# Slots and gates in another order, and the norms' results turned by DMAs, in a decoder layer on eight cores

### What is the reference?

```python
h = layer_norm(ALPHA * h + 0.5 * swiglu(h, w_up, w_down), g, b)     # first and last
```

```python
qa, ka, va, qr, kr, vr, gr, ga, gb = split(x @ w_in)
A = window_attention(qa, ka, va)                # 8 heads of 64, window 128, blocks of 128 tokens
R = head_group_norm(retention(rotary(qr), rotary(kr), vr)) * silu(gr)
h = layer_norm(ALPHA * h + (sigmoid(ga) * (A @ w_ao) + sigmoid(gb) * (R @ w_ro)) @ w_o, g, b)
```

### Which lines change?

The program still computes the same. What moves:

- The turning of the two norms' results: SP issues a transposing DMA from `hb` to `hT` right after the store of the tile; `pe_hT` and `act_hT` are gone. Who waited for the eviction waits for the DMA's semaphore (`t_hT`), `hb`'s next use too.
- Start: three units ahead of the setup products on PE and ACT.
- Slots: the order on PE, ACT, DVE and POOL; `qk` is doubled; the sampled projection stands ahead of slot 0 (`SMP_SLOT` = 0); `act_oa` and `act_on` of a block come one slot later, `act_rT` in the middle of the exponentials; in the state slots one product stands ahead of line 928's projection and three behind it.
- Gates: `WO_AT`, sixteen mixed units, three to an output product, a buffer of its own for group 4's `mT` (where the caches lay), the loads of `wo` and of the two caches at other gates on POOL, and `act_hb` only after 512 further columns of gates or units.

```diff
-NINT = 8
+NINT = 16
...
-WO_AT = [10, 12, 13, 15, 17, 19, 21, 23, 26, 29, 31, 34, 37, 39]
+WO_AT = [11, 13, 15, 17, 19, 21, 23, 26, 29, 31, 34, 37, 39]
...
-SMP_SLOT = 2
+SMP_SLOT = 0
...
-        qk = Z.alloc("qk", [128, 8, 128], BF16)
+        qk = [Z.alloc("qk", [128, 8, 128], BF16) for _ in range(2)]
...
+        mT += [mT[0], mT[1], at(A0 + 36864, "mT", [128, 8, GROUPS[4][1]], BF16)]
...
+                if stage < 2:
+
+                    g, lc = place(t)
+                    e.wait_ge(sem("a_hb"), ln_no(stage, i) + 1)
+                    e.dma_start_transpose(out=hT[g][:, :, lc:lc + n], in_=hb[0:n]).then_inc(sem("t_hT"), 16)
...
-            if g >= 2 and dt == 0:
+            if g in (2, 3) and dt == 0:
                 e.wait_ge(sem("p_wo"), TILES_OF[g - 2][-1] + 1)
...
-                        e.wait_ge(sem("st_vn"), 16)
-                        e.wait_ge(sem("ld_vw"), 16)
-                        e.dma_start(out=vwn[0:1, :, :], in_=vws[:, 127:128, :].rearrange("b r c -> r b c")).then_inc(sem("ld_vw"), 16)
+                    if i == 4:
+                        pool_r(e, 15)
+                    if i == 6:
...
                         e.dma_start(out=wo[:].rearrange("p a b -> p (a b)"), in_=wo_d).then_inc(sem("ld_wo"), 16)
+                    if i == 8:
+
+                        e.dma_start(out=kwT[:], in_=ckT).then_inc(sem("ld_kw"), 16)
+                        e.dma_start(out=vwn[:], in_=cvr).then_inc(sem("ld_vw"), 16)
+                    if i == 14:
+
+                        e.wait_ge(sem("ld_vw"), 16)
+                        e.dma_start(out=vwn[0:1, :, :], in_=vws[:, 127:128, :].rearrange("b r c -> r b c")).then_inc(sem("ld_vw"), 16)
...
-            u = 0
-            while done < NT:
-                for _ in range(2):
-                    o.append(("up", u))
-                    u += 1
-                o.append(("hT", done - 1))
-                o.append(("wo", done))
-                done += 1
-            for _ in range(2):
+            for u in range(3 * (NT - done) + 4):
                 o.append(("up", u))
-                u += 1
+                if u % 3 == 2 and done < NT:
+                    o.append(("hT", done - 1))
+                    o.append(("wo", done))
+                    done += 1
...
-                    e.wait_ge(sem("a_hT"), NT + TILES_OF[g][-1] + 1)
+                    e.wait_ge(sem("t_hT"), 16 * (NT + TILES_OF[g][-1] + 1))
...
-                if f == 0 and i:
-                    pe_hT(e, 1, i - 1, 6 + (i - 1) % 2)
...
-                e.wait_ge(sem("p_hT"), k)
+                e.wait_ge(sem("t_hT"), 16 * k)
             e.copy(out=hb[0:n], in_=xr(stage, i)[0:n]).then_inc(sem("a_hb"), 1)
...
-                        act_hb(e, 1, late)
-                        late = None
+                        wait -= GROUPS[GORD[i][0]][1]
+                        if wait <= 0:
+                            act_hb(e, 1, late)
+                            late = None
...
             for s in range(16):
                 dve_E(e, s, own)
+                dve_rot(e, s)
                 if s >= 1:
                     dve_scm(e, s - 1)
                     dve_S(e, s - 1)
-                dve_rot(e, s)
-                if s >= 1:
                     dve_PT(e, s - 1)
```

More of the change, by code:

```diff
@@ L752, in pe_unit @@
             ins.then_inc(sem("p_up"), 1)
[L754 to L759, removed]
-                e.wait_ge(sem("a_hT"), k - 1 if stage == 1 else k)
-            for kc in range(8):
-                ins = e.transpose(out=psT16[bank][:, kc * 128:kc * 128 + n], in_=hb[0:n, kc * 128:(kc + 1) * 128], identity=identb[0:n, 0:n])
-            ins.then_inc(sem("p_hT"), 1)
         def pe_down(e, f):
@@ L865, in pe_qkT @@
             for i in range(8):
[L866 removed]
+                ins = e.transpose(out=psT16[5][:, i * 128:(i + 1) * 128], in_=qk[k % 2][:, i, :], identity=identb[:])
             ins.then_inc(sem("p_qkT"), 1)
@@ L1074, in pe_prog @@
         def pe_prog(e):
+            for u in range(3):
+                pe_unit(e, 0, u)
             e.wait_ge(sem("ld_set"), 16 * 7)
@@ L1149, in pe_prog @@
                     pe_wo(e, i)
-                elif what == "hT":
-                    pe_hT(e, 2, i, 6)
-                else:
+                elif what == "up":
                     pe_unit(e, 1, i)
@@ L1172, in act_hb @@
             if k:
-                e.wait_ge(sem("p_hT"), k)
+                e.wait_ge(sem("t_hT"), 16 * k)
             e.copy(out=hb[0:n], in_=xr(stage, i)[0:n]).then_inc(sem("a_hb"), 1)
-        def act_hT(e, stage, i, bank):
-            t = ln_tiles(stage)[i]
-            n, c0 = geom(t)
-            g, lc = place(t)
-            e.wait_ge(sem("p_hT"), ln_no(stage, i) + 1)
-            e.copy(out=hT[g][:, :, lc:lc + n], in_=psT16[bank].rearrange("p (a b) -> p a b", b=128)[:, :, 0:n]).then_inc(sem("a_hT"), 1)
         def act_ct(e, n):
@@ L1212, in act_exp @@
             for h in range(8):
+                if h == 4 and s >= 2:
+                    act_rT(e, s - 2, 4)
                 e.activation(out=E[s % 2][:, h, :], in_=E[s % 2][:, h, :], func=AF.Exp, bias=sm[:, 1, h:h + 1], accum_out=sm[:, 2, h:h + 1])
@@ L1259, in act_prog @@
         def act_prog(e):
+            for u in range(3):
+                act_unit(e, 0, u)
             e.wait_ge(sem("set_p"), 1)
@@ L1264, in act_prog @@
             e.copy(out=biasx[:], in_=ps[:, 7, 0:128]).then_inc(sem("set_done"), 1)
-            for u in range(NU):
+            for u in range(3, NU):
                 act_unit(e, 0, u)
@@ L1271, in act_prog @@
                 act_hb(e, 0, i)
-                if i:
-                    act_hT(e, 0, i - 1, 6 + (i - 1) % 2)
-            act_hT(e, 0, NT - 2, 6 + (NT - 2) % 2)
             nct = 0
-            for n in range(4):
+            for n in range(5):
                 if n == 3:
                     act_hb(e, 0, NT - 1)
+                    e.wait_ge(sem("p_smp"), 1)
+                    e.copy(out=smp[:].rearrange("p a b -> p (a b)"), in_=ps[:, 7, :]).then_inc(sem("a_smp"), 1)
+                    e.wait_ge(sem("p_kvs"), 1)
+                    e.copy(out=kvs[:], in_=ps[0:NS, 0, 0:256]).then_inc(sem("a_kvs"), 1)
                 act_ct(e, nct)
                 nct += 1
-            act_hT(e, 0, NT - 1, 6 + (NT - 1) % 2)
-            act_ct(e, nct)
-            nct += 1
             for s in range(16):
                 act_E(e, s)
+                if s >= 2:
+                    act_oa(e, s - 2)
+                    act_on(e, s - 2)
                 if s >= 1:
@@ L1349, in act_prog @@
                 elif what == "wo":
-                    late = i
+                    late, wait = i, 512
                 elif what == "hT":
@@ L1354, in act_prog @@
                         late = None
-                    act_hT(e, 1, i, 6)
-                else:
+                elif what == "up":
                     act_unit(e, 1, i)
                     if late is not None:
-                        act_hb(e, 1, late)
-                        late = None
+                        wait -= 256
+                        if wait <= 0:
+                            act_hb(e, 1, late)
+                            late = None
             for u in range(NINT, NU):
```

118 lines of the change are left out of this document (55 added, 63 removed).

### What does the profiler show before the change?

The page is one execution under the profiler, slowest core; times in us unless marked ns, Lnnn a source line. Parts: engine busy times, 40 slices in busy tenths (PEclk is TensorE's granted clock), DMA queues, the critical chain, the costliest instruction groups (busy, mean ns, idle before and its releaser), DMA issues.

```text
span 1645.3 us, 23200 instructions; the slowest of 8 cores (1628.4 to 1645.3 us)
## 1 busy us (share of the span) xinstructions
PE 1483.0 (90%) x8351; PEld 782.1 (48%) x8351; DVE 677.6 (41%) x1165; ACT 400.7 (24%) x925; POOL 283.8 (17%) x308
## 2 busy tenths in 40 slices
PE   4999999999999777877887989887899999999996
PEld 2555555544444333444443434554365555554442
DVE  0222222245555566665542455544422222225554
ACT  1111111111224555554342222222211111110000
POOL 2000001011111232222232222221010111101111
PEclk9999999999999788887788999998999999999998
DMA  9393335022494000000129211223154555332331
GB/s 154 58 148 58 58 58 84 28 79 90 125 188 115 7 6 6 6 16 29 50 58 194 60 65 65 77 65 104 51 98 90 113 109 112 91 111 92 112 110 61
DMA packets 45808, 131.68 MB, mean 80 GB/s; under 512 B 5496, under 2 KB 9344, under 8 KB 44896
## 3 DMA queue, kind: packets, MB, share of 16 engines
q0 software_dynamic: 16448, 54.05, 21.0%
q1 hardware_dynamic: 29248, 76.14, 14.2%
HBM read 154.20 MB, written 32.09 MB: 113 GB/s over the span
## 4 chain that ended last, share of the span: by engine, by line
PE 78%; DVE 9%; ACT 4%; issue 4%; DMA 3%; POOL 0%; DVEq 0%; SPq 0%; ACTq 0%; POOLq 0%
PE ps L750 37%; PE ps L780 20%; PE ps L928 4%; PE ps L1041 4%; PE ps L819 2%; PE ps L1010 2%; PE ps L1005 2%; DVE xm L1414 2%; DVE xm L1411 1%; ACT on L1226 1%; PE ps L1021 1%; PE ps L762 1%; DMA Jm<-cset 1%; DMA vwn<-cvr 1%; PE ps L1026 1%
## 5 line engine op out<-in xcount | busy, mean ns | idle before, releaser
L750 PE MATMUL ps<-hT,wup 128*128 128x512 bf16 (+2 forms) x3520 | 617.2, 338 | 0.0
L750 PEld LDWEIGHTS ps<-hT,wup 128*128 128x128 bf16 x3520 | 344.6, 98 | 271.8 <-issue 3.3
L780 PE MATMUL ps<-wdn,actT 128*128 128x512 bf16 (+1 forms) x1496 | 325.9, 379 | 2.5 <-DVE actT L1385 2.5
L1385 DVE TENSOR_TENSOR actT<-sg,ps 128x512 bf16<-128x512 f32 (+2 forms) x220 | 128.5, 584 | 465.1 <-ACT sg L1166 465.1
L1166 ACT ACTIVATE sg<-ps 128x512 f32<-128x512 f32 (+2 forms) x220 | 113.3, 515 | 497.9 <-PE ps L750 494.4
L780 PEld LDWEIGHTS ps<-wdn,actT 128*128 128x128 bf16 (+1 forms) x1496 | 144.7, 97 | 176.6 <-issue 3.9
L570 POOL TENSOR_TENSOR mvt<-mvt,cst 128x1 f32<-128x1 f32 x51 | 58.9, 1155 | 502.1 <-DVE mvt L1403 502.1
L1396 DVE SCALAR_TENSOR_TENSOR xr<-ps,xr 128x1024 f32<-128x1024 f32 (+1 forms) x34 | 41.6, 1224 | 136.3 <-PE ps L780 136.3
L1010 PE MATMUL ps<-hT,gw 128*128 128x512 bf16 (+2 forms) x320 | 67.6, 359 | 11.6 <-ACT tb L1257 11.6
L1005 PE MATMUL ps<-hT,gw 128*128 128x512 bf16 (+2 forms) x320 | 65.0, 349 | 13.9 <-ACT ta L1253 13.5
L928 PE MATMUL ps<-w1b,hT 128*128 128x512 bf16 x256 | 74.7, 457 | 0.0
(11 more groups left out here) (180 smaller groups left out, 1338.6 us busy)
## 6 DMA issues: line engine op xcount, KB each, us to landing
wup<-f1u POOLq DMA_DIRECT2D x22, 512.0 KB, 7.2
wup<-f2u POOLq DMA_DIRECT2D x22, 512.0 KB, 6.6
xr<-xp SPq DMA_DIRECT2D x16, 512.0 KB, 4.0
res<-xr SPq DMA_DIRECT2D x16, 512.0 KB, 3.0
xm<-res SPq DMA_DIRECT2D x16, 512.0 KB, 3.2
res<-xm SPq DMA_DIRECT2D x16, 512.0 KB, 2.6
xr<-res SPq DMA_DIRECT2D x16, 512.0 KB, 3.6
yp<-xr SPq DMA_DIRECT2D x16, 512.0 KB, 2.6
```

The source lines that it names most:

```text
L750: ins = e.matmul(ps[:, b + half, 0:n], lhsT=wup[(j + 2) % 6][:, kc, half, :], rhs=hT[g][:, kc, :], start=(kc == 0), stop=(kc == 7))
L780: ins = e.matmul(ps[0:n, 2 * (i % 3) + dh, :], lhsT=actT[g][:, j, lc:lc + n], rhs=wdn[:, j, dh * 512:(dh + 1) * 512], start=(j == 0), stop ...
L1385: e.tensor_tensor(out=actT[g][:, j, :], in0=sg[u % 3][:, 0:n], in1=ps[:, 2 * pair_of(f, u) + 1, 0:n], op=ALU.mult).then_inc(sem("d_act"), 1)
```

### What were the times without the change?

| | us |
|---|---|
| median of three runs (1643.04 to 1645.19) | 1643.91 |
| profiled execution, its own time | 1647.02 |
| profiled execution, span of the slowest core | 1645.3 |

### What was predicted before the run?

Feed-forward stages were dense on TensorE; a chain across engines set the mixer slots, and PE's waits cost time in the gates. Gains of 2.9 (start, prologue), 70 (slots) and 60 (gates), 133 us, gave 1511 us, range 1485 to 1535.

### Faster or slower?

The edit saved 6.0% of the run time.

| | before | predicted | after |
|---|---|---|---|
| median, us | 1644.6 | 1511 | 1546.5 |
| ratio to before | | 0.919 | 0.940 (95% interval 0.938 to 0.942) |
| span of the profiled run, slowest core | 1645.3 | 1512 | 1544.0 |
| fourth unit starts | 35.4 | 31.1 | 31.2 |
| first scores (slot 0) | 516.3 | 513.4 | 537.6 |

The change saves 101 us of the span where 133 were forecast. Of the 32 that are missing, 24 lie ahead of slot 0, 11 in the slots, and the part behind the slots came out 3 better. One of the four executions of the changed kernel took 1598.7 us with four of its cores at a lower granted clock; the medians in this document count such executions, the ratios do not.

A forecast was written before the change was run, and what follows sets the result against it.

The forecast's parts named there:

- slower slots: Mixer slots, first rival: PE stays at the lower granted clock, 3 us more in ten slots, 1541 us; chance 0.20.
- Start: Kernel start: three units ahead of the setup products; the fourth unit starts at 31.1 instead of 35.4, 4.3 us gained.
- First down product and the prologue: Ahead of slot 0: sixteen transposes leave PE, 7.2 us; first scores at 513.4 instead of 516.3, 2.9 gained, start included.
- five microseconds of wait for the sixteenth at the sampled projection: Ahead of slot 0: allowance for transposes queueing behind stores while weights load; 5 us, ends 0 and 25.
- L: Landing time of one transposing DMA, shown by no row; taken as 4.3 us, ends 2.7 and 15.4.
- ACT's `hb` waiting for the transpose of the tile before: Named sign that the forecast is wrong: ACT's `hb` held by the previous tile's transposing DMA; no size given.
- PE's long stand: Named sign that the forecast is wrong: PE standing long at the sampled projection ahead of slot 0.
- Slots, the bound: Mixer slots: DVE becomes the bound at 14.3 us a slot, ten such slots 143 us.
- Slots, second and third qa/ka products: Slots 4 and 8 to 11: extra products wait for a bank or an eviction, 9.5 us in all.
- State slots: Slots 12 to 15: third product's load comes late and PE idles before the projection; 21.5 us each, 84 for four.
- Gates: Gates and first units of the second feed-forward: waits and seventeen transposes go, 73.6 us less 13 given back, net 60.
- the transposes become the pace: Prologue and gates, second rival: single-buffered `hb` costs L + 1.5 per tile; 1559 us at L = 10.7; chance 0.11.

The follow-up runs named there:

- the kernel with PE's transposes: The changed kernel with tiles 9 to 15 of the first norm turned by TensorE and evicted by ScalarE, the others by DMA: 1516.6 us, ratio 0.923.
- the run without DMAs: The changed kernel with its orders kept but all transposes of both norms back on TensorE with ScalarE's evictions, no transposing DMA: 1532.1 us, ratio 0.932.

### Why was the prediction right or wrong?

- **Direction and stages.** The stages with idle engines were the ones that gained, and those that were dense did not move. The time lies between 1483 and 1566, 35 us above the value. It is outside the forecast's own 1485 to 1535 (0.56) and in the 1535 to 1555 that the prediction put down to slower slots (0.20). That it falls there is luck: 24 of the us were lost ahead of the slots, by the mechanism whose case began at 1555.
- **Start.** Right: 31.20 for 31.1.
- **First down product and the prologue: the step that failed.** The down product ended at 494.4 (493.5 forecast). What failed is the term "five microseconds of wait for the sixteenth at the sampled projection are my allowance (ends 0 and 25)": PE stood 27.0 us (10.64 and 16.36), and at the qa/ka products. Around these waits the five products took 12.5 us instead of 8.7; the sampled projection took 2.7 instead of 5.2. Against the kernel with PE's transposes the first scores came 27.5 us later (537.6 against 510.1). Behind the term stands the upper end of L, 15.4 us, taken from a store under the weight loads. The row was the right place but the wrong kind: in the changed kernel a store of 512 KB from that stretch landed in 28.8 us and the transpose of 256 KB in 49.4. That its 256-byte packets are the reason is likely, not shown. Nor did the sum see that the plain DMAs would be slowed in turn, above all the reload of `xr` (32.5 us) that PE's first wait hangs on. Of the signs that the prediction named, "ACT's `hb` waiting for the transpose of the tile before" came; PE's long stand came one step ahead of the sampled projection. The case had 0.11.
- **L elsewhere.** 4.3 taken, 3.3 measured. The estimate of 10.5 us from the Trainium skill's page "VectorE: DVE Perf Modes", section "The three transpose paths", is contradicted outside the loads by the 3.3. Its page "Advanced Engine Details and Errata", section "X-Bar Transpose (TRN2)", says that such DMAs run as fast as plain ones. Outside the loads the trace comes near that (a plain load of the same 256 KB, `stR`, lands in 2.6); beside the weight loads it does not hold.
- **Slots, the bound.** Right in kind: DVE, 13.92 us for 14.3, at a clock of 1.00, shown by one operation more on either engine.
- **Slots, second and third qa/ka products.** Mechanism right, size too small: 9.5 forecast, 15.8 measured (slots 4 and 8 to 11 take 85.4, less five of 13.92). I priced only the wait for the bank; but the rotary projection stands behind it, and DVE, the bound, then idles for that, 3.5 us in slot 8.
- **State slots.** Mechanism right. 84 were forecast, 91.5 measured on the slowest core, but 84.7 to 91.5 on the eight, so the size was met on some of them. The wait for the third product's load is there (2.2 us each), and so is PE's idle time ahead of the projection. Behind it sixteen matmuls took 5.3 to 6.4 us in three of the four slots of the slowest core; on core 5, with 84.7 us, in one of the four, and 3.6 in the others.
- **Gates.** Right: 63 for 60, the waits of the earlier trace rows gone, 4.5 for 5 us ahead of unit 16. The run with `hb` early shows that the 512 columns carry the part on `ta`, the run without DMAs that some 7 to 12 us hang on the transposes.
- **The rivals.** The second ("the transposes become the pace") came true, but only for the tiles under the weight loads: in the gates one tile has some 12 us and its transpose takes 3.2. The first, slots at a lower clock, did not.

### What carries over to other kernels?

Before a DMA of many small packets takes over from an engine, look at what else the DMA queues carry at that moment. A transfer of the same or more bytes is no bound for its landing there (15.4 us for the store, 49.4 for the transpose), and neither is an estimate from the other queue's packet size (10 us worked out, 18.3 measured). A transfer that is off the path everywhere else can be the path where weights load; there either keep the engine's version or load the weights in smaller packets. And a wait that delays the producer of the bounding engine can cost more than its own length: 2.1 us ahead of the second product of slot 4 went with a slot of 18.1 us, which with that product in another bank took 14.15.

### What was not expected of the hardware?

From 460 to 490 us, with PE busy throughout, the windows of the changed kernel, of the one with PE's transposes, and of the one with small packets (the last two columns are the DMA engines' share and GB/s):

```profile
460.00:490.00 30.00, 30.00 (x141) 13.58 (x140) 7.60 (x9) 0.00 (x0) 3.92 (x4) 1.00 1.22 42
```

```profile
460.00:490.00 30.00, 29.84 (x155) 14.34 (x157) 16.22 (x22) 6.17 (x6) 5.45 (x5) 1.00 0.84 179
```

```profile
460.00:490.00 30.00, 29.89 (x138) 13.58 (x139) 14.98 (x21) 2.09 (x2) 10.06 (x11) 1.00 1.22 208
```

With transposes beside large packets the DMA engines count as busier than without and move a quarter of the bytes, 42 GB/s against 179. Not every core shows this: in the same 30 us the other seven cores of the changed kernel move 48 to 199 GB/s, those of the kernel with PE's transposes 178 to 217. What the engines do in that time, and why it differs by core, was not tried and stays open.

The sampled projection, 32 matmuls of 16 columns of weights, took 1.90 us here and 3.59 in the earlier trace rows behind an idle time of 4.3 us.
